# A decoder trunk on one core: turning each tile's expert sum in the ring's banks, copying the tokens of even tiles early, and writing the logistic as half of one plus tanh

## The chip, the cores and the metric

The kernel runs on one core of one Trainium2 chip. Every time here is device time in microseconds (us); where "ns" stands, it is nanoseconds. The time of a kernel is the median of its runs, lower is better, and everything is float32.

## The reference, cut to what matters

Two layers (`DEPTH = 2`), 512 tokens, width 1024. In each layer a mixer of three branches (pooling, state space, attention) is gated by a logistic, projected and added to `x`; then PEER looks up 128 experts for every token and adds their weighted sum.

```python
for l in range(DEPTH):
    h = rmsnorm(x, norm1_g[l])
    z = h @ w_in[l]                    # pool | ssm | q | k | v | 3 branch gates
    ...
    g = jax.nn.sigmoid(gate_logits).reshape(B, L, N_BRANCHES, D)
    merged = g[:, :, 0] * y_pool + g[:, :, 1] * y_ssm + g[:, :, 2] * y_attn
    x = x + merged @ w_out[l]
    h2 = rmsnorm(x, norm2_g[l])
    x = x + peer_ffn(h2, peer_wq[l], peer_k1[l], peer_k2[l], peer_u[l], peer_v[l])
return rmsnorm(x, final_g)

# inside the state space branch
y = jax.nn.gelu(y.reshape(B, L, SSM_WIDTH))
val, gate = jnp.split(y @ w_glu, 2, axis=-1)
return val * jax.nn.sigmoid(gate)

# inside peer_ffn, for each chunk of 128 tokens: 8 heads x 16 experts
a = jnp.einsum('cd,ckd->ck', hx, u_tab[e])
return jnp.einsum('ck,ckd->cd', g * jax.nn.gelu(a), v_tab[e])
```

## The kernel before

**Stages and tiles.** The work is cut into four stages (`STAGES`; `u` in the names of items: layer `u // 2`, 256 tokens each) and eight tiles of 128 tokens (tile `2u` and `2u + 1` belong to stage `u`). A stage is a list of items: `squares` and `mean` (RMS norm), projections (`ssm_u`, `q`, `k`, `v`, `pool_u`), attention (`att_*`), the state space (`ssm_x`, `ssm_y`), `glu_gate`/`glu_val`, `branch`/`gate` (12 pairs: one projection of a branch and one of its gate logits), `out`, and the query: `wq` and `score` for 8 heads, `top` and `settle` on VectorE (the 16 best experts of a head, in 22 steps), and `htok`, which turns the normed tokens from columns to rows.

**Picks.** A tile has 128 picks. For each, GpSimd issues an indirect DMA that gathers a row of 2048 numbers for each of the 128 tokens (1 MB) into one of `NR = 8` row buffers; VectorE forms the dot product with the tokens (L2143; the tokens stand in PSUM banks 6 and 7, `TOKEN_BANK`); after each two picks ScalarE applies gelu (L1480) and VectorE multiplies by the softmax share (L2154). Then the second half of the row is summed with this weight: on TensorE (L1182, two matmuls of 512 columns with a diagonal that ScalarE makes, L1462) into PSUM banks 4 and 5 (`SUM_BANK`), or, for some odd picks, on VectorE (L1838) into `tile_sum`. The end of the sum frees the row buffer, and the next gather into that buffer waits for this.

**The plan.** `make_plan` writes the order of all engines before the kernel is built: slot by slot, at most one dot product (`u`) and one sum (`v`), and beside them as many steps of items as a budget per engine allows (`SLOT_US` = 2.6 with a pick in the slot, `FREE_US` = 2.0 without). These budgets decide the order only. Each engine then runs its list in order and waits on semaphores. Items on TensorE that write PSUM take banks 0 to 3 in turn (`RINGED`, the ring).

**Between two tiles.** After pick 127 of a tile, item `drain` runs in three parts: VectorE adds the banks 4 and 5 to `tile_sum` (L2116, L2118; `sum_joined`), TensorE turns `tile_sum` back into the same two banks with 8 transposes (L964; `sum_turned`), and VectorE adds them to `x` (L2125; `x_home`). The first sum of the next tile on TensorE waits for `x_home`, since it writes the banks that L2125 reads:

```python
if k == 0 and tile:
    pe.wait_ge(x_home, 2 * tile)
```

The planner likewise lets no sum of a tile start before the tile ahead has gone through all three parts.

**Tokens.** All four `htok` items of a stage stand at the end of its query, behind the eighth `score`; from stage 1 on they also wait until every dot product of the stage ahead is planned. `t = 0` is copied straight into banks 6 and 7 (L1394), `t = 1` into `h_tok` in SBUF (L1401), from where `hload` takes it over at the odd tile.

## Time and profile before

| what | value |
|---|---|
| median of 3 runs | 3542.54 us (3542.4 to 3544.26) |
| the profiled execution's own time | 3546.33 us |
| its span | 3544.5 us |
| TensorE busy | 3030.0 us, 85% of the span |
| VectorE busy | 2715.3 us, 77% |
| ScalarE busy | 1061.7 us, 30% |
| bytes moved by DMA | 1299.16 MB, of which gathers 1087.72 MB |
| loads of a ScalarE table | 270 |

The span runs from the first to the last instruction of the profiled execution. A busy share is a mean over the whole span, through stages with different limits; which resource sets the pace of a stretch is read from the windows below. "DMA share" in a window is the mean busy share of the core's 16 DMA engines; it reaches 1.01 to 1.02 where they are never idle.

### The profile page before, as it was taken

The numbers are of one execution on the slowest core, as the hardware profiler recorded it, in microseconds if no ns is written. First come the engines' busy times: TensorE is split into PE (matmuls) and PEld (weight loads), VectorE is DVE, ScalarE is ACT, GpSimd is POOL, SyncE is SP. The second block draws the span as 40 slices with busy tenths as digits, with TensorE's granted clock in tenths as the row PEclk, the third lists the DMA queues.
The fourth block names the chain that finished last, engine by engine and source line by source line (L and its number), as shares of the span: only waits on it lengthen the run. The fifth ranks groups of instructions, "written<-read, shape, count | busy, mean of one in ns | idle before, by whom it ended". The sixth has DMA issues, their size and how long they took to land.

```text
span 3544.5 us, 37294 instructions
## 1 busy us (share of the span) xinstructions
PE 3030.0 (85%) x11036; PEld 1952.5 (55%) x11036; DVE 2715.3 (77%) x6651; ACT 1061.7 (30%) x2433; POOL 1048.3 (30%) x1090
## 2 busy tenths in 40 slices
PE   8999989889999689788998679888998777777775
PEld 7788766456766356355775347445776422223222
DVE  6575698987668798889767888888867989855555
ACT  2341143334322143343322233333421233221111
POOL 1010023332223332333223333333223333333332
PEclk9999999999999789989999889999999989999997
DMA  4335589999999999999999999999999999999997
GB/s 175 119 125 207 203 345 410 413 405 361 403 406 412 375 370 418 406 398 376 408 400 406 398 367 417 412 398 385 395 409 404 391 370 421 421 419 381 420 421 288
DMA packets 214343, 1299.16 MB, mean 367 GB/s; under 512 B 23872, under 2 KB 28352, under 8 KB 82944
## 3 DMA queue, kind: packets, MB, share of 16 engines
q0 software_dynamic: 151504, 1087.72, 75.8%
q1 hardware_dynamic: 62640, 209.06, 15.3%
q8 instruction: 91, 1.49, 0.2%
q14 instruction: 108, 0.88, 0.1%
HBM read 1282.01 MB, written 14.68 MB: 366 GB/s over the span
## 4 chain that ended last, share of the span: by engine, by line
PE 49%; DMA 23%; DVE 20%; issue 5%; ACT 3%; POOL 0%; DVEq 0%; ACTq 0%; POOLq 0%
DMA heap<-table_uv,heap 23%; PE ps L952 22%; PE ps L1182 17%; DVE heap L2143 8%; PE ps L1119 4%; DVE heap L1838 2%; PE ps L1012 2%; ACT heap L1462 1%; PE ps L1063 1%; PE ps L1069 1%; PE ps L1103 1%; DVE temp L2009 1%; PE ps L1081 0%; PE ps L993 0%; DVE rms L1953 0%
## 5 line engine op out<-in xcount | busy, mean ns | idle before, releaser
L1182 PE MATMUL ps<-heap 128*128 128x512 f32 x2792 | 1446.2, 653 | 436.9 <-ACT heap L1462 418.3
L923 POOL DMA_INDIRECT heap<-table_uv,heap x1024 | 1012.4, 989 | 2158.1 <-PE ps L1182 1778.7
L2143 DVE CUSTOM_DVE_ANT_0 heap<-heap,ps 128x1024 f32<-128x1024 f32 x1016 | 1233.8, 1217 | 382.4 <-DMA heap<-table_uv,heap 379.5
L1182 PEld LDWEIGHTS ps<-heap 128*128 128x128 f32 x2792 | 533.5, 202 | 1143.1 <-ACT heap L1462 668.4
L952 PE MATMUL ps<-hT,ring 128*128 128x256 f32 x3840 | 875.8, 383 | 11.3 <-DVE hT L1957 6.3
L952 PEld LDWEIGHTS ps<-hT,ring 128*128 128x128 f32 x3840 | 736.1, 193 | 169.7 <-issue 69.7
L1480 ACT ACTIVATE heap<-heap 128x2 f32<-128x2 f32 x512 | 104.0, 203 | 1505.5 <-DVE heap L2143 1503.1
L1838 DVE SCALAR_TENSOR_TENSOR heap<-heap 128x1024 f32<-128x1024 f32 x319 | 408.1, 1279 | 4.0 <-DVE xT L2066 2.9
L1462 ACT ACTIVATE heap<-ident,heap 128x128 f32<-128x128 f32 x698 | 267.9, 391 | 169.9 <-DVE heap L2154 164.0
L2154 DVE SCALAR_TENSOR_TENSOR heap<-heap 128x2 f32<-128x2 f32 x512 | 111.1, 217 | 182.1 <-ACT heap L1480 175.3
L1480 ACT ACT_TABLE_LOAD x122 | 156.5, 1283 | 5.4
L1119 PE MATMUL ps<-temp,ring 128*128 128x256 f32 x640 | 149.8, 382 | 1.5 <-ACT temp L1334 1.0
L1119 PEld LDWEIGHTS ps<-temp,ring 128*128 128x128 f32 x640 | 121.7, 191 | 26.7 <-issue 10.9
L952 PE MATMUL ps<-temp,ring 128*128 128x256 f32 x512 | 117.3, 388 | 5.9 <-DVE temp L2058 5.9
L952 PEld LDWEIGHTS ps<-temp,ring 128*128 128x128 f32 x512 | 99.3, 195 | 28.9 <-issue 15.5
L1353 ACT ACTIVATE temp<-ps 128x512 f32<-128x512 f32 x48 | 28.7, 598 | 226.8 <-PE ps L952 226.8
L1012 PE MATMUL ps<-ring,hT 128*128 128x256 f32 x384 | 86.4, 380 | 0.0
L2143 DVE DVE_READ_ACCUMULATOR2_ANT heap<- 128x1 f32 x1024 | 84.4, 82 | 0.0
L1287 ACT ACTIVATE temp<-ps 32x512 f32<-32x512 f32 x96 | 56.5, 588 | 88.9 <-PE ps L952 82.9
L1012 PEld LDWEIGHTS ps<-ring,hT 128*128 128x128 f32 x384 | 72.8, 190 | 16.5 <-issue 7.2
L1069 PEld LDWEIGHTS ps<-temp 128*128 128x128 f32 x432 | 64.3, 219 | 29.5 <-issue 28.8
L1416 ACT ACT_TABLE_LOAD x54 | 69.3, 1283 | 3.0
(270 smaller groups left out, 2518.1 us busy)
## 6 DMA issues: line engine op xcount, KB each, us to landing
ring<-weights SPq DMA_DIRECT2D x344, 512.0 KB, 8.5
ring<-ssm_par SPq DMA_DIRECT2D x36, 512.0 KB, 11.9
heap<-table_uv,heap POOLq DMA_INDIRECT x1024, 9.8
ssm_par<-heap POOLq DMA_DIRECT2D x20, 512.0 KB, 5.1
ring<-weights SPq DMA_DIRECT2D x20, 256.0 KB, 7.8
ssm_par<-heap POOLq DMA_DIRECT2D x8, 256.0 KB, 3.9
xT<-x_cm SPq DMA_DIRECT2D x2, 512.0 KB, 5.0
heap<-ssm_bc POOLq DMA_DIRECT2D x2, 512.0 KB, 8.8
```

Source lines behind the costliest of these rows:

```text
L923: pool.indirect_dma_start(rows[:, j, :], None, table_uv, bass.IndirectOffsetOnAxis(expert[:, tile % 2, k:k + 1], 0)).then_inc(row_landed[j ...
L952: mm = pe.matmul(ps[:, b, i * width:(i + 1) * width], piece(u, name, k * P, P), src[:, k, :], start=(k == 0), stop=(k == rows_n - 1))
L1012: mm = pe.matmul(ps[:, b, tt * 256:(tt + 1) * 256], hT[:, k, tt * P:(tt + 1) * P], piece(u, names[k // 4], (k % 4) * 256, 256), start=(k = ...
L1069: mm = pe.matmul(ps[:, b, (j % 4) * P:(j % 4 + 1) * P], srow[:, j * P:(j + 1) * P], weigh_d, start=True, stop=True)
L1119: mm = pe.matmul(ps[:, b, j * N:(j + 1) * N], piece(u, ("branch", mm2, br), (rows_n * j + k) * P, P), src[:, k, :], start=(k == 0), stop=( ...
L1182: mm = pe.matmul(ps[:, SUM_BANK + half, :], diag[:, PE_TURN[v] % DIAGS, :], rows[:, v % NR, D + half * 512:D + (half + 1) * 512], start=(k ...
L1416: act.activation(gate, gate, ACT.Exp, accum_out=gate_s[:, u % 2, h:h + 1]).then_inc(exp_gate, 1)
L1462: act.activation(diag[:, n % DIAGS, :], ident[:], ACT.Copy, scale=w_st[:, g % WIDE, v % GROUP:v % GROUP + 1]).then_inc(diag_ready, 1)
L1480: act.activation(gelu_st[:, n % WIDE, :], act_st[:, n % WIDE, :], ACT.Gelu_apprx_tanh).then_inc(gelued, 1)
L1838: dve.scalar_tensor_tensor(tile_sum, rows[:, v % NR, D:], w, tile_sum, ALU.mult, ALU.add).then_inc(row_free[v % NR], 1)
L2143: dve.tensor_tensor_reduce(row, row, token, 1.0, 0.0, ALU.mult, ALU.add, act_st[:, g % WIDE, pick % GROUP:pick % GROUP + 1]).then_inc(dott ...
L2154: dve.scalar_tensor_tensor(w_st[:, g % WIDE, :], gelu_st[:, g % WIDE, :], share, gates[:, tile % 2, k:k + GROUP], ALU.mult, ALU.mult).then ...
```

## The change

Three edits. The line numbers in the names of order rows are those of the kernel they come from.

**Sums turned in the ring.** `drain` keeps its first part only. Two new items `home` (one for each half) turn `tile_sum` into a bank of the ring, and VectorE adds that bank to `x`. The planner puts them ahead of the next item of the list once the drain is planned. The first sum of the next tile waits for `sum_joined`. `RING_UNITS` and the banks are now known only when the plan is made, and the three `final` items share one bank.

**Early tokens.** `htok` with `t = 0` leaves the list of the query. The planner puts it in once the first `score` is planned (stage 0), or once the last dot products of the stage ahead are near (`u >= 2 * stage * PICKS - 3`) and the second norm is done; its copy on ScalarE waits in a queue of its own for the last of those dot products.

**The logistic.** ScalarE computes tanh(a/2) in place of the logistic of a. VectorE forms (tanh + 1) times the branch, and the factors of a half go into instructions that are there already: the sum of the branches and the addition to `x`.

```diff
-    return out + [("htok", u, t, half) for t in range(2) for half in range(2)]
+    return out + [("htok", u, 1, half) for half in range(2)]
...
     if kind == "squares":
-        return [end("drain", 2 * u - 4 + i) for i in range(2)] if u >= 2 else []
+        home = [end("home", 2 * u - 4 + i, half) for i in range(2) for half in range(2)] if u >= 2 else []
+        return home + ([end("htok", u - 1, t, 1) for t in range(2)] if u else [])
+    if kind == "home":
+        return [end("drain", u)]
...
-        if v < u and (v % PICKS or v == 0 or (("drain", v // PICKS - 1), 2) in done) and v // GROUP * GROUP + GROUP <= u and (v // GROUP * GROUP + GROUP - 1) in end_of \
+        if v < u and (v % PICKS or v == 0 or (("drain", v // PICKS - 1), 0) in done) and v // GROUP * GROUP + GROUP <= u and (v // GROUP * GROUP + GROUP - 1) in end_of \
...
-        while at < len(order) and pe > 0:
+        while pe > 0:
+            if left is None:
+                for stage in waiting_tokens:
+                    if ready([(("score", 0, 0), 0)], s) if stage == 0 else u >= 2 * stage * PICKS - 3 and ready([(("mean", stage, 1), 2)], s):
+                        waiting_tokens.remove(stage)
+                        order[at:at] = [("htok", stage, 0, half) for half in range(2)]
+                    break
+                if homes and ready([(("drain", homes[0]), 0)], s):
+                    order[at:at] = [("home", homes[0], half) for half in range(2)]
+                    homes.popleft()
+            if at == len(order):
+                break
             item = order[at]
-            if item[0] == "htok" and item[1] and u < 2 * item[1] * PICKS:
-                break
...
+        if queue["TOKENS"]:
+            first = 2 * queue["TOKENS"][0][0][1] * PICKS
+            if first == 0 or u >= first and end_of[first - 1] < s:
+                act = run("TOKENS", 100.0, s, slot["ACT"])
...
+                elif kind == "home":
+                    _, tile, half = item
+                    pe.wait_ge(sum_joined, 2 * (tile + 1))
+                    for c in range(4):
+                        mm = pe.transpose(ps[:, b, c * P:(c + 1) * P], tile_sum[:, half * 512 + c * P:half * 512 + (c + 1) * P], ident[:])
+                        if c == 3:
+                            end(mm)
+                        yield
...
                 if k == 0 and tile:
-                    pe.wait_ge(x_home, 2 * tile)
+                    pe.wait_ge(sum_joined, 2 * tile)
...
-                    act.activation(glu_sigmoid, ps[:, b, :], ACT.Sigmoid).then_inc(glu_sig, 1)
+                    act.activation(glu_tanh, ps[:, b, :], ACT.Tanh, scale=0.5).then_inc(glu_sig, 1)
...
-                    act.activation(sig[u][:, n % 2, :], ps[:, b, :], ACT.Sigmoid).then_inc(gate_sig, 1)
+                    act.activation(turn[u][:, n % 2, :], ps[:, b, :], ACT.Tanh, scale=0.5).then_inc(gate_sig, 1)
...
-                        st.step(dve.tensor_tensor(gated[u], ps[:, by, :], sig[u][:, n % 2, :], ALU.mult))
+                        st.step(dve.scalar_tensor_tensor(gated[u], turn[u][:, n % 2, :], 1.0, ps[:, by, :], ALU.add, ALU.mult))
...
-                        dve.tensor_tensor(to, to, gated[u], ALU.add).then_inc(gate_used, 1)
+                        dve.scalar_tensor_tensor(to, gated[u], 0.5 if br == 1 else 1.0, to, ALU.mult, ALU.add).then_inc(gate_used, 1)
...
-                    dve.tensor_tensor(dst, dst, ps[:, b, :].rearrange("p (m t) -> p m t", m=2), ALU.add).then_inc(x_mixed, 1)
+                    dve.scalar_tensor_tensor(dst, ps[:, b, :].rearrange("p (m t) -> p m t", m=2), 0.5, dst, ALU.mult, ALU.add).then_inc(x_mixed, 1)
```

**Where instructions move.** Four pairs of excerpts, each first of before and then of the changed kernel.

TensorE at the end of the first stage's query (L952 `wq`, L1132 `score`, L1141 `htok`, L993 the next norm, L1182 the sum of a pick), before:

```order
190 L952 MATMUL ps<-hT,ring 128x256 x16
191 L1132 MATMUL ps<-keysT,temp 128x128 x4
192 L952 MATMUL ps<-hT,ring 128x256 x16
193 L1132 MATMUL ps<-keysT,temp 128x128 x4
194 L1141 MATMUL ps<-ident,hT 128x128 x16
195 L993 MATMUL ps<-hT,mean_ones 128x256 x6
196 L1182 MATMUL ps<-heap 128x512 x2
```

Before, all queries of the stage stand ahead of the tokens and of the first sum. TensorE at the second query of the same stage in the changed kernel (L980 `wq`, L1154 `score`, L1163 `htok`, L1212 the sum of a pick):

```order
179 L1154 MATMUL ps<-keysT,temp 128x128 x4
180 L980 MATMUL ps<-hT,ring 128x256 x16
181 L1163 MATMUL ps<-ident,hT 128x128 x8
182 L1154 MATMUL ps<-keysT,temp 128x128 x4
183 L980 MATMUL ps<-hT,ring 128x256 x16
184 L1154 MATMUL ps<-keysT,temp 128x128 x4
185 L980 MATMUL ps<-hT,ring 128x256 x6
186 L1212 MATMUL ps<-heap 128x512 x2
187 L980 MATMUL ps<-hT,ring 128x256 x3
188 L1212 MATMUL ps<-heap 128x512 x2
189 L980 MATMUL ps<-hT,ring 128x256 x3
```

The first tokens are turned behind the second `wq`, and the sums of picks begin inside the fourth `wq`, between pieces of the remaining four.

TensorE from tile 6 to tile 7 (L1182 sum, L964 turning the sum, L974 the final norm), before:

```order
1125 L1182 MATMUL ps<-heap 128x512 x248
1126 L964 MATMUL ps<-ident,heap 128x128 x8
1127 L1182 MATMUL ps<-heap 128x512 x8
1128 L974 MATMUL ps<-hT,mean_ones 128x128 x8
1129 L1182 MATMUL ps<-heap 128x512 x226
```

The eight transposes stand ahead of the next tile's sums. The same place in the changed kernel (L1212 sum, L1171 `home`, L996 the final norm):

```order
1185 L1212 MATMUL ps<-heap 128x512 x248
1186 L1171 MATMUL ps<-ident,heap 128x128 x5
1187 L1212 MATMUL ps<-heap 128x512 x2
1188 L1171 MATMUL ps<-ident,heap 128x128 x3
1189 L1212 MATMUL ps<-heap 128x512 x8
1190 L996 MATMUL ps<-hT,mean_ones 128x128 x8
1191 L1212 MATMUL ps<-heap 128x512 x220
```

A whole sum now lies between the pieces of `home`; on the engine's list the sums of the next tile no longer stand behind `x_home`.

VectorE at the same place (L2143 a dot product and its read-out, L2118 the join, L2125 the addition to `x`, L2154 the weights), before:

```order
5323 L2143 ISA heap<-heap,ps 128x1024
5324 L2143 ISA heap 128x1
5325 L2118 COPY heap<-ps 128x512 x2
5326 L2154 SCALAR_TENSOR_TENSOR heap<-heap 128x2
5327 L2143 ISA heap<-heap,ps 128x1024
5328 L2143 ISA heap 128x1
5329 L2125 TENSOR_TENSOR xT<-xT,ps 128x4x128 x2
5330 L2143 ISA heap<-heap,ps 128x1024
5331 L2143 ISA heap 128x1
```

The join and the addition have one dot product between them. The same place in the changed kernel (L2172, L2147, L2153, L2183):

```order
5318 L2172 ISA heap<-heap,ps 128x1024
5319 L2172 ISA heap 128x1
5320 L2147 COPY heap<-ps 128x512 x2
5321 L2183 SCALAR_TENSOR_TENSOR heap<-heap 128x2
5322 L2172 ISA heap<-heap,ps 128x1024
5323 L2172 ISA heap 128x1
5324 L2172 ISA heap<-heap,ps 128x1024
5325 L2172 ISA heap 128x1
5326 L2153 TENSOR_TENSOR xT<-xT,ps 128x4x128
```

The join stands where it stood, and the addition comes in two halves, one slot or more later.

ScalarE in the gates of stage 1 (L1353 the gate's function, L1480 gelu, L1462 the diagonal), before:

```order
416 L1353 ACT_TABLE_LOAD
417 L1353 ACTIVATE temp<-ps 128x512
418 L1480 ACT_TABLE_LOAD
419 L1480 ACTIVATE heap<-heap 128x2
420 L1462 ACTIVATE heap<-ident,heap 128x128
421 L1353 ACT_TABLE_LOAD
422 L1353 ACTIVATE temp<-ps 128x512
423 L1480 ACT_TABLE_LOAD
424 L1480 ACTIVATE heap<-heap 128x2
```

Each gate has a table load ahead of it and one behind it. The same place in the changed kernel (L1383, L1510, L1492):

```order
414 L1383 ACTIVATE temp<-ps 128x512
415 L1510 ACTIVATE heap<-heap 128x2
416 L1492 ACTIVATE heap<-ident,heap 128x128
417 L1510 ACTIVATE heap<-heap 128x2
418 L1492 ACTIVATE heap<-ident,heap 128x128
419 L1383 ACTIVATE temp<-ps 128x512
420 L1510 ACTIVATE heap<-heap 128x2
```

The gate and the gelu stand beside each other with no load between. Over the whole kernel the list of ScalarE holds 194 table loads, 270 before.

## Rows read from the trace of the kernel before

**Rows 1.** The page: the 40 slices, busy tenths and rate of the DMA engines.

```profile
DMA  4335589999999999999999999999999999999997
GB/s 175 119 125 207 203 345 410 413 405 361 403 406 412 375 370 418 406 398 376 408 400 406 398 367 417 412 398 385 395 409 404 391 370 421 421 419 381 420 421 288
```

**Rows 2.** Windows: busy us (instructions) of each engine, TensorE clock, DMA share, GB/s.

```profile
395.00:475.00 80.00, 65.94 (x284) 49.81 (x283) 75.23 (x268) 21.45 (x54) 13.76 (x15) 0.94 0.67 258
475.00:825.00 350.00, 320.09 (x1224) 203.43 (x1223) 310.26 (x775) 136.03 (x310) 117.14 (x116) 0.95 1.01 411
...
825.00:855.00 30.00, 23.78 (x103) 15.17 (x102) 25.48 (x68) 12.25 (x26) 8.10 (x9) 0.89 0.80 300
855.00:1250.00 395.00, 343.15 (x1242) 237.39 (x1240) 282.54 (x567) 95.44 (x207) 118.34 (x120) 0.92 0.99 396
1250.00:1280.00 30.00, 23.44 (x63) 12.47 (x64) 24.49 (x66) 12.36 (x25) 9.26 (x10) 0.70 0.75 283
...
1645.00:1675.00 30.00, 25.87 (x99) 17.56 (x98) 28.46 (x83) 7.86 (x18) 8.16 (x8) 0.86 0.81 314
...
2065.00:2095.00 30.00, 22.14 (x53) 10.64 (x52) 23.80 (x55) 12.80 (x26) 9.39 (x10) 0.77 0.81 313
...
2455.00:2485.00 30.00, 23.57 (x95) 15.81 (x94) 23.99 (x62) 9.98 (x21) 7.41 (x8) 0.83 0.81 307
...
2865.00:2895.00 30.00, 21.73 (x59) 10.54 (x57) 24.86 (x67) 12.62 (x25) 8.86 (x10) 0.89 0.88 348
...
3195.00:3225.00 30.00, 23.06 (x61) 11.06 (x60) 17.96 (x37) 7.80 (x21) 8.85 (x9) 0.77 0.79 304
```

**Rows 3.** Timeline around the change from tile 6 to tile 7: start, us, instruction, idle.

```profile
3201.14 0.94 POOL L923 DMA_INDIRECT heap<-table_uv,heap  x1 [3.57 <-PE ps L1182]
3202.75 1.28 DVE L2118 COPY heap<-ps 128x512 f32<-128x512 f32 x2
...
3204.09 1.97 PE L964 MATMUL ps<-ident,heap 128*128 128x128 f32 x8 [3.22 <-DVE heap L2118]
3206.09 1.29 DVE L2125 TENSOR_TENSOR xT<-xT,ps 128x512 f32<-128x512 f32 x2 [0.67 <-PE ps L964]
...
3207.53 6.25 PE L1182 MATMUL ps<-heap 128*128 128x512 f32 x7 [1.47 <-DVE xT L2125]
...
3211.55 0.95 POOL L923 DMA_INDIRECT heap<-table_uv,heap  x1 [9.47 <-PE ps L1182]
```

**Rows 4.** Timelines where picks begin: the gather queue, then VectorE's first dot product.

```profile
393.08 1.04 POOL L923 DMA_INDIRECT heap<-table_uv,heap  x1 [52.25 <-DVE heap L1947]
...
455.58 0.94 POOL L923 DMA_INDIRECT heap<-table_uv,heap  x1 [52.56 <-PE ps L1182]
...
447.08 1.21 DVE L2143 CUSTOM_DVE_ANT_0 heap<-heap,ps 128x1024 f32<-128x1024 f32 x1
```

**Rows 5.** DMA issues: count, KB each, median us from issue to landing.

```profile
heap<-table_uv,heap POOLq DMA_INDIRECT x1024, 9.8
```

**Rows 6.** Groups by line: busy us, mean ns of one, idle before, releasers.

```profile
L923 POOL DMA_INDIRECT heap<-table_uv,heap x1024 | 1012.4, 989 | 2158.1 <-PE ps L1182 1778.7 <-DVE heap L1838 245.7 <-issue 77.5
L2143 DVE CUSTOM_DVE_ANT_0 heap<-heap,ps 128x1024 f32<-128x1024 f32 x1016 | 1233.8, 1217 | 382.4 <-DMA heap<-table_uv,heap 379.5 <-DVE stats L2009 0.4 <-DVE temp L1763 0.4
...
L1838 DVE SCALAR_TENSOR_TENSOR heap<-heap 128x1024 f32<-128x1024 f32 x319 | 408.1, 1279 | 4.0 <-DVE xT L2066 2.9 <-DVE temp L2047 0.5 <-DVE heap L2154 0.2
...
L1480 ACT ACT_TABLE_LOAD x122 | 156.5, 1283 | 5.4
L2154 DVE SCALAR_TENSOR_TENSOR heap<-heap 128x2 f32<-128x2 f32 x512 | 111.1, 217 | 182.1 <-ACT heap L1480 175.3 <-DVE stats L2009 2.4 <-DVE carry L1767 1.0
...
L1353 ACT ACT_TABLE_LOAD x43 | 55.2, 1283 | 1.2 <-ACT temp L1320 0.3 <-ACT temp L1274 0.2
...
L1957 DVE SCALAR_TENSOR_TENSOR hT<-xT,vec,rms 128x256 f32<-128x256 f32 x64 | 29.0, 497 | 0.3
...
L2053 DVE TENSOR_TENSOR temp<-ps,temp 128x512 f32<-128x512 f32 x32 | 22.0, 688 | 15.6 <-ACT temp L1353 12.7 <-PE ps L952 1.7 <-issue 0.5
```

More of the change, by code:

```diff
@@ L180 @@
 RINGED = ("masks", "mean", "ssm_u", "ssm_x", "ssm_y", "q", "k", "v", "att_s", "att_p", "att_o", "pool_u", "mix", "glu_gate", "glu_val",
-          "branch", "gate", "out", "wq", "score", "htok", "tb", "wt")
+          "branch", "gate", "out", "wq", "score", "htok", "tb", "wt", "home")
 def weight_of(item, part):
@@ L200, in weight_of @@
             "pb": (44, .2), "pd": (8, .6), "ptb": (18, .55), "pca": (24, .55), "ptab": (75, .3), "wt": (4, .29),
[L201 removed]
+            "drain": (2, .7), "home": (1, .7), "final": (9, .5)}.get(kind, (1, .3))
 def final_part(kind):
@@ L433, in enqueue @@
             return
-        if eng == "DVE" and item[0] == "drain":
+        if eng == "DVE" and item[0] in ("drain", "home"):
             eng = "DRAIN"
+        elif eng == "ACT" and item[0] == "htok" and item[2] == 0:
+            eng = "TOKENS"
         elif eng == "DVE" and item[0] in ("top", "settle"):
@@ L467, in make_plan @@
     s = 0
-    while at < len(order) or v < TILES * PICKS or any(queue.values()) or shut or finals:
+    while at < len(order) or v < TILES * PICKS or any(queue.values()) or shut or finals or homes:
         slot = {"u": None, "v": None, "PE": [], "ACT": [], "DVE": []}
@@ L491, in make_plan @@
             tokens += 2
-        while finals and ready([(("drain", FINALS[finals[0]][0]), 2)] + prior(("final", finals[0])), s):
+        while finals and ready([(("home", FINALS[finals[0]][0], half), 1) for half in range(2)] + prior(("final", finals[0])), s):
             enqueue(("final", finals.popleft()), 0, s)
@@ L514, in make_plan @@
                     break
-                if item in UNIT and bank_before(UNIT[item]) is not None:
-                    if not ready([bank_holder(bank_before(UNIT[item]))], s):
+                if item[0] in RINGED:
+                    before = bank_before(len(units))
+                    if before is not None and not ready([bank_holder(units[before])], s):
                         break
+                    units.append(item)
                 left = weight_of(item, 0)[0]
@@ L1833, in sum_pick @@
                     if tile:
-                        dve.wait_ge(sum_turned, tile)
+                        dve.wait_ge(tiles_done, UNIT[("home", tile - 1, 1)] + 1)
                     dve.tensor_scalar(tile_sum, rows[:, v % NR, D:], w, None, ALU.mult).then_inc(row_free[v % NR], 1)
```

124 lines of the change are left out of this document (61 added, 63 removed).

## The prediction

> **What bounds the kernel now.** I read the page first. From the seventh slice on the DMA engines stand at 9 tenths or more and move about 400 GB/s [rows 1]; TensorE is busier on average (85%), but its share says nothing about who waits. The windows settle it: from 475 to 825 us the DMA share is 1.01 at 411 GB/s while TensorE is busy 320 and VectorE 310 of 350 us [rows 2]. GpSimd's gather queue waits for a row buffer to come free, behind the sums on TensorE (1778.7 us in all), and VectorE waits 379.5 us for rows that have not landed [rows 6]. That is a loop of eight buffers round a saturated transfer: a gathered pick is 1087.72 / 1024 = 1.06 MB, or 2.58 us at 411 GB/s, and nothing that makes an engine faster inside such a stretch shortens it. So time can only be won where the DMA share falls below 1.01. I price that as (1.01 - share) x length:
>
> - 395 to 475 us, where the picks begin: 0.34 x 80 = 27.2 us [rows 2].
> - Around the seven changes of tile, 30 us each with shares 0.80, 0.75, 0.81, 0.81, 0.81, 0.88 and 0.79: 6.3 + 7.8 + 6.0 + 6.0 + 6.0 + 3.9 + 6.6 = 42.6 us [rows 2].
> - Between them little: 0.02 x 395 = 7.9 us from 855 to 1250, none from 475 to 825 [rows 2]. Nothing in the diff works on that.
>
> Together about 70 us that the change can reach. Before 395 us there are no gathers, and the rate is low [rows 1]; that part is TensorE and VectorE work which keeps its order.
>
> **Early tokens: the start.** The first gather is issued at 393.08, eight fill the buffers, and the ninth waits 52.56 us, until 455.58. The first dot product runs at 447.08 only, because it needs the tokens in banks 6 and 7, and these stand behind the eighth `score` [rows 4]. In the changed plan (I counted its slots) the first dot product comes 30 slots earlier, at 203 instead of 233, one slot behind `settle` of head 0, and the sums lie between the remaining `wq` pieces. No transfer is removed; gathers move forward, and the weights of the `wq` pieces still have to come. So the most this gives is the idle transfer time, 27.2 us, and not 30 slots. Against it: the first dot product now stands on VectorE right behind head 0 and waits for the first row to land, 9.8 us [rows 5], and the tops of heads 1 to 7 stand behind it, on an engine that was busy 75.2 of those 80 us [rows 2]. So VectorE is nearly a bound there itself. What it can put off are the tops of tile 1: their `settle` of head 0 comes 108 slots ahead of its first use before and 45 in the changed plan, and from 475 to 825 VectorE has 350 - 310.3 = 39.7 us free [rows 2] to take them in. I take 27.2 - 9.8 = 17 us. Bounds: 27 if the head work hides the landing, and 5 if VectorE can put nothing off and only its own idle time (80 - 75.2) comes back.
>
> **Sums turned in the ring: seven changes of tile.** At the last of them the join (L2118) ends at 3204.03, the eight transposes and the addition follow until 3207.38, and the next tile's first sum starts at 3207.53. The gather queue pauses from 3201.14 to 3211.55, 10.4 us where 2.58 is the pace [rows 3]. In the changed kernel that sum needs the join alone: 3.5 us earlier, 7 x 3.5 = 24.5 us as it stands. The transposes (1.97 us) and additions (1.29 us) are still paid, on engines with room in the following slots, and the norm of the next stage behind them is not urgent. What stays: the join still waits for the last sum and stands behind a dot product; it ends at 3204.03; seven matmuls of a sum took 6.25 us there [rows 3], so one sum of two takes 1.8 us, the first buffer is free at 3205.8, and the pause is 4.7 us, 2.1 over the pace. 42.6 - 7 x 2.1 = 28 us gained, a little more than the 24.5, since the plan also drops slots without a dot product after the start (13 before, 4 now: 2, 1 and 1 ahead of tiles 2, 4 and 6). I take 28. Bounds: 42, all of it, and 12, half of the 24.5, if the ring's in-order `home` pieces or late weights take the place of `x_home`.
>
> **The logistic.** Of 270 table loads 76 go. One takes 1283 ns [rows 6], so ScalarE saves 97.5 us of 1061.7. It was 30% busy. Most of the loads that go lie in the gates of stages 1 to 3, where the transfer is saturated, and there I cost them at nothing: what hides them is the row that has not landed. They shorten VectorE's wait for gelu (175.3 us in all [rows 6]), which helps it keep up. Before 395 us ten loads go (19 table loads up to the first head's exponential, 9 now); VectorE waited 12.7 us for a gate's function in the whole run [rows 6], and TensorE covers most of that. I take 2 us, between 0 and 10. On VectorE 104 instructions of 128x512 become `scalar_tensor_tensor`. The trace has that form at 128x256 with 497 ns and 128x1024 with 1279 ns, which by a straight line is 758 ns at 512, against 688 for the plain one [rows 6]: 0.07 x 104 = 7.3 us, hidden in the merges, and no more than those 7 us where nothing covers it.
> The Trainium skill (ScalarE: Activation LUTs, What ACT_TABLE_LOAD costs) puts a switch of table at 1283 ns of load and about 1380 ns of drain. The trace agrees with the load; by the page's sum ScalarE would be given back 76 x 2.66 = 202 us rather than 97.5, and my total would stay as it is, since neither lies on the path. Another page (DMA: Bandwidth & Descriptors, Where 436 GB/s comes from) says that for loads from HBM a limit of about 358 GB/s binds and not the fabric's 435. If that were so, 1299.16 MB would need 3629 us and no gap could be worth anything; the windows at 411 GB/s contradict it.
>
> **Sum.** 17 + 28 + 2 = 47 us. The profiled execution took 3546.33 us, 1.8 us more than its span and 3.8 more than the median; from the median, 3542.5 - 47 = 3495 us.
>
> **Rivals.**
>
> - *Almost all idle time goes.* The gathers at the start hide the landing, and at a change of tile the eight buffers bridge the join: 27 + 42 + 2 to 10 gives 3463 to 3471. For it: VectorE has free time behind the start. Against it: the pause of 4.7 us at each tile, worked out above, and VectorE's 75 of 80. Below 3480: 0.17.
> - *The start gives back little.* VectorE is the bound from 395 to about 500; dot products moved forward push head work back, and what was gained shows up as lower DMA share later. Then 5 + 28 - 2, 3511, and with the boundaries at their low end 3525. For it: 75.2 of 80. 3511 to 3535: 0.17.
> - *No change*, within 0.2% (7 us, about what a measurement of this kernel can tell from none): both terms near their low ends and something lost elsewhere. 0.04.
> - *Slower: the experts of tiles 2, 4 and 6 come too late.* With the picks 29 further on when the second query starts (pick 228 instead of 199), `settle` of head 0 is planned 18 slots ahead of its first use instead of 46 at tile 2 (33 and 37 instead of 46 and 44 at tiles 4 and 6). A gather cannot be issued without it, so all eight buffers would stand empty. A slot is worth about 3 us (3105 us from 395 to 3500 over some 1040 slots); 18 slots are 54 us, of which the eight buffers ahead need 8 x 2.58 = 21. The queue starves only if the query comes over 33 us later than planned, and the change becomes slower when more than 47 + 7 = 54 us is lost this way, 18 us at each of three tiles. Against it: VectorE is busy 282.5 of the 395 us ahead of tile 2, and the share there is 0.99 [rows 2]. 0.07.
> - *The likeliest*, 3480 to 3511, 0.55.
>
> **How the numbers follow.** Faster by over 0.2% is 0.55 + 0.17 + 0.17 = 0.89, the same 0.04, slower 0.07. The low bounds sum to 17 us (3525) and the high ones to 80 (3462). I give 3460 to 3525, which leaves out most of no change, slower, and a sliver on either side, together about 0.18.
>
> **What would show it.** Right: the first dot product about 10 us behind the first gather, near 403 to 406, and no 50 us gap in the gather queue; a DMA share of 0.85 to 0.95 in the 80 us after the first gathers; at each change of tile a pause of 4 to 6 us in place of 10.4, with the first sum waiting for L2145 or L2147 and not for the addition; 194 table loads, none ahead of gates in a merge except behind another set; the stretches between at 1.01 still. Wrong: DMA share below 0.95 in the 100 us ahead of tile 2, 4 or 6, with the gather queue waiting for the expert indices; VectorE without free time up to 800 us and rows that wait for it; or TensorE waiting at `home` while sums queue behind it. If the total lands at 3495 but the start gave 30 or the boundaries 15, my terms were wrong even so.

## The result and the profile after

| kernel | median (us) | runs from | to |
|---|---|---|---|
| before | 3542.47 | 3533.72 | 3544.26 |
| after | 3431.61 | 3429.2 | 3435.11 |

The ratio is 0.9693, 95% interval 0.9675 to 0.9711: faster by 111 us, where 47 were forecast and 82 was the end of the range. The direction was right; the size was 2.4 times the forecast, and even the rival "almost all idle time goes" (3463 to 3471) stopped short of it. The profiled execution took 3431.73 us.

The page of the changed kernel, the lines that answer to [rows 1, 5, 6]:

```profile
DMA  5335699999999999999999999999999999999997
GB/s 181 115 128 199 245 418 407 417 410 404 409 405 416 419 404 414 406 399 408 417 410 419 419 395 417 407 416 390 416 408 419 413 410 419 410 420 399 421 421 300
...
L951 POOL DMA_INDIRECT heap<-table_uv,heap x1024 | 1004.3, 981 | 2051.6 <-PE ps L1212 1542.7
...
L2172 DVE CUSTOM_DVE_ANT_0 heap<-heap,ps 128x1024 f32<-128x1024 f32 x1016 | 1231.4, 1217 | 297.6 <-DMA heap<-table_uv,heap 292.8
...
L1510 ACT ACT_TABLE_LOAD x90 | 115.5, 1283 | 3.7
...
heap<-table_uv,heap POOLq DMA_INDIRECT x1024, 11.4
```

Of the 33 slices from the seventh to the 39th thirteen were below 400 GB/s [rows 1] and four are now; the lowest was 361 and is 390. VectorE waits 292.8 us for rows (379.5 before). And one number went up: the median time from issue to landing of a gather, from 9.8 to 11.4 us. From the issue and landing times, 3.3 gathers were in flight on average before and 3.9 now. Each takes longer while the total moves faster; that line turned out to be the key to the missing 64 us (111 less the 47 forecast).

Windows of the changed kernel, columns as in [rows 2]: the start, the stretches of tile 0 and of tiles 1 to 2, and the seven changes of tile.

```profile
390.00:470.00 80.00, 72.36 (x287) 50.51 (x286) 62.81 (x180) 24.82 (x58) 27.61 (x29) 0.98 1.00 407
470.00:785.00 315.00, 281.52 (x1054) 179.40 (x1053) 279.21 (x711) 125.96 (x287) 100.82 (x102) 0.94 1.01 411
785.00:815.00 30.00, 26.99 (x99) 14.44 (x98) 24.44 (x47) 6.63 (x19) 12.18 (x11) 1.00 1.00 396
815.00:1180.00 365.00, 343.66 (x1356) 245.37 (x1355) 293.69 (x666) 93.05 (x213) 115.03 (x118) 0.99 1.01 412
1180.00:1210.00 30.00, 28.09 (x124) 20.42 (x123) 28.93 (x80) 10.92 (x26) 7.49 (x8) 1.00 0.97 385
1575.00:1605.00 30.00, 23.89 (x64) 11.47 (x65) 24.46 (x60) 9.04 (x23) 10.31 (x11) 0.89 1.00 393
1975.00:2005.00 30.00, 21.72 (x66) 11.33 (x65) 25.61 (x66) 12.93 (x28) 10.46 (x11) 0.83 0.91 359
2360.00:2390.00 30.00, 25.39 (x90) 13.63 (x89) 22.55 (x61) 13.78 (x29) 9.23 (x9) 0.89 0.90 348
2755.00:2785.00 30.00, 23.36 (x64) 11.74 (x64) 26.13 (x76) 13.21 (x28) 9.27 (x10) 0.94 0.99 395
3085.00:3115.00 30.00, 24.03 (x68) 11.56 (x68) 16.95 (x32) 8.85 (x25) 9.66 (x10) 0.89 0.89 352
```

Read the last two columns against [rows 2]. The start went from 0.67 at 258 GB/s to 1.00 at 407: next to no idle transfer is left there. At the changes 283 to 348 GB/s became 348 to 396. And from 815 to 1180 the rate is 412 where the same tile had 396 before, with a share of 0.99 then and 1.01 now. The share moved by 2 hundredths, the rate by 4%.

**The same time by rate.** Both kernels move the same bytes, and windows of 2.5 us with a share of 1 or more average 417 GB/s before and 419 now; I take 418 as full (the last two tiles, behind the last weights, reach 417 to 422). So each stretch can be charged (418 - rate) / 418 x length, summed over windows of 2.5 us between the same gathers (gathers 0 to 40 are the start, eight gathers before to 22 after the first of a tile are its change):

| stretch | before | after | gain | my term |
|---|---|---|---|---|
| start | 32.5 | 1.2 | 31 | 17 |
| seven changes of tile | 70.6 | 23.9 | 47 | 28 |
| the stretches between | 56.6 | 23.1 | 33 | 0 |
| all (with both ends) | 162 | 49 | 113 | 47 |

These 113 us are nearly all of the 115 by which the spans of the two traces differ; the first gather comes 2.5 us earlier. So the question is only why the transfer is fuller, above all in the stretches on which, as I wrote, nothing in the diff works.

The timeline of the changed kernel at the last change, which answers to [rows 3]:

```profile
3092.02 0.94 POOL L951 DMA_INDIRECT heap<-table_uv,heap  x1 [2.04 <-PE ps L1212]
3095.02 1.28 DVE L2147 COPY heap<-ps 128x512 f32<-128x512 f32 x2
3096.45 5.96 PE L1212 MATMUL ps<-heap 128*128 128x512 f32 x8 [4.70 <-DVE heap L2147]
...
3100.47 0.94 POOL L951 DMA_INDIRECT heap<-table_uv,heap  x1 [7.52 <-PE ps L1212]
3102.24 0.71 PE L1171 MATMUL ps<-ident,heap 128*128 128x128 f32 x5
```

The first sum waits for the join (L2147) as forecast, 0.15 us behind its end; the transposes (L1171) come 6 us later, between sums. The pause of the gather queue is 3100.47 - 3092.02 = 8.45 us, not the forecast 4.7. Over the seven changes the longest pauses of the queue sum to 70.6 us before and 50.6 now.

What the edit was to remove, it did remove. From the end of the join to the next tile's first sum the seven changes took 3.9, 4.7, 3.7, 4.7, 4.9, 4.8 and 3.5 us before, 30.3 in all, and take 0.15 each now, with 1.4 at tile 2, 2.3 in all: 28 us less.

### The profile page after: what moved, and what is told of

Same layout as the page of the kernel before. It is cut to its first block, busy times and chain, and to the rows that moved or that the text cites. A ratio compares the mean times of both kernels' runs of the same rounds, so it can differ in the third digit from the quotient of the medians.

```text
span 3429.6 us, 37392 instructions
## 1 busy us (share of the span) xinstructions
PE 2991.7 (87%) x11096; PEld 1939.1 (57%) x11096; DVE 2686.1 (78%) x6636; ACT 990.4 (29%) x2372; POOL 1038.9 (30%) x1090
## 4 chain that ended last, share of the span: by engine, by line
PE 47%; DMA 25%; DVE 19%; issue 5%; ACT 3%; POOL 0%; DVEq 0%; ACTq 0%; POOLq 0%
DMA heap<-table_uv,heap 25%; PE ps L980 21%; PE ps L1212 16%; DVE heap L2172 8%; PE ps L1141 4%; PE ps L1034 2%; DVE heap L1868 2%; PE ps L1125 1%; ACT heap L1492 1%; PE ps L1085 1%; PE ps L1091 1%; DVE temp L2039 1%; PE ps L1103 1%; PE ps L1015 1%; DVE heap L2183 0%
## 5 line engine op out<-in xcount | busy, mean ns | idle before, releaser
L1212 PE MATMUL ps<-heap 128*128 128x512 f32 x2852 | 1434.4, 637 | 380.0 <-ACT heap L1492 359.7
L2172 DVE CUSTOM_DVE_ANT_0 heap<-heap,ps 128x1024 f32<-128x1024 f32 x1016 | 1231.4, 1217 | 297.6 <-DMA heap<-table_uv,heap 292.8
L1212 PEld LDWEIGHTS ps<-heap 128*128 128x128 f32 x2852 | 535.5, 199 | 1056.2 <-ACT heap L1492 589.3
L980 PE MATMUL ps<-hT,ring 128*128 128x256 f32 x3840 | 873.9, 382 | 11.0 <-DVE hT L1987 6.0
L980 PEld LDWEIGHTS ps<-hT,ring 128*128 128x128 f32 x3840 | 732.6, 192 | 174.2 <-issue 76.2
L1510 ACT ACTIVATE heap<-heap 128x2 f32<-128x2 f32 x512 | 104.0, 203 | 1327.9 <-DVE heap L2172 1323.2
L1868 DVE SCALAR_TENSOR_TENSOR heap<-heap 128x1024 f32<-128x1024 f32 x304 | 389.0, 1280 | 0.8 <-DVE heap L2183 0.8
L1492 ACT ACTIVATE heap<-ident,heap 128x128 f32<-128x128 f32 x713 | 282.0, 396 | 307.6 <-DVE heap L2183 298.3
L2183 DVE SCALAR_TENSOR_TENSOR heap<-heap 128x2 f32<-128x2 f32 x512 | 110.2, 215 | 168.9 <-ACT heap L1510 160.4
L1141 PE MATMUL ps<-temp,ring 128*128 128x256 f32 x640 | 150.5, 384 | 1.5 <-ACT temp L1364 1.0
L1141 PEld LDWEIGHTS ps<-temp,ring 128*128 128x128 f32 x640 | 121.9, 192 | 26.9 <-issue 11.0
L980 PE MATMUL ps<-temp,ring 128*128 128x256 f32 x512 | 115.5, 383 | 7.8 <-DVE temp L2088 7.8
L1510 ACT ACT_TABLE_LOAD x90 | 115.5, 1283 | 3.7
L980 PEld LDWEIGHTS ps<-temp,ring 128*128 128x128 f32 x512 | 98.1, 192 | 30.2 <-issue 17.4
L1383 ACT ACTIVATE temp<-ps 128x512 f32<-128x512 f32 x48 | 28.7, 597 | 289.8 <-PE ps L980 289.8
L2172 DVE DVE_READ_ACCUMULATOR2_ANT heap<- 128x1 f32 x1024 | 84.9, 83 | 0.0
L1446 ACT ACT_TABLE_LOAD x62 | 79.5, 1283 | 2.7
## 6 DMA issues: line engine op xcount, KB each, us to landing
ring<-ssm_par SPq DMA_DIRECT2D x36, 512.0 KB, 11.4
heap<-table_uv,heap POOLq DMA_INDIRECT x1024, 11.4
```

Source lines behind the costliest of these rows:

```text
L980: mm = pe.matmul(ps[:, b, i * width:(i + 1) * width], piece(u, name, k * P, P), src[:, k, :], start=(k == 0), stop=(k == rows_n - 1))
L1141: mm = pe.matmul(ps[:, b, j * N:(j + 1) * N], piece(u, ("branch", mm2, br), (rows_n * j + k) * P, P), src[:, k, :], start=(k == 0), stop=( ...
L1212: mm = pe.matmul(ps[:, SUM_BANK + half, :], diag[:, PE_TURN[v] % DIAGS, :], rows[:, v % NR, D + half * 512:D + (half + 1) * 512], start=(k ...
L1446: act.activation(gate, gate, ACT.Exp, accum_out=gate_s[:, u % 2, h:h + 1]).then_inc(exp_gate, 1)
L1492: act.activation(diag[:, n % DIAGS, :], ident[:], ACT.Copy, scale=w_st[:, g % WIDE, v % GROUP:v % GROUP + 1]).then_inc(diag_ready, 1)
L1510: act.activation(gelu_st[:, n % WIDE, :], act_st[:, n % WIDE, :], ACT.Gelu_apprx_tanh).then_inc(gelued, 1)
```

## The experiments

All twelve medians beside the kernel before, ratios with their 95% interval. "Lag" is counted in the written plan: by how many slots the sums of a tile (`v`) stand behind its dot products (`u`), tile 0 to 7.

| kernel | median | ratio | lag of tiles 0 to 7 | landing (us) |
|---|---|---|---|---|
| before | 3542.5 | 1 | 3 4 3 4 3 4 3 4 | 9.8 |
| e1 logistic alone | 3537.06 | 0.9977 (0.9965 to 0.9989) | as before | 10.1 |
| e4 tokens alone | 3533.44 | 0.9976 (0.9961 to 0.9991) | 3, then 4 in seven | 9.1 |
| e6 after, lag 4 | 3508.07 | 0.9894 (0.9845 to 0.9943) | 4 in all | 9.1 |
| e7 before, lag 3 | 3498.54 | 0.9871 (0.9845 to 0.9896) | 3 in all | 11.0 |
| e3 ring alone | 3471.82 | 0.9777 (0.9745 to 0.9809) | 3 in all | 10.9 |
| e5 after, late start | 3464.75 | 0.9775 (0.9746 to 0.9804) | 3 in all | 11.0 |
| e8 tokens and lag 3 | 3458.01 | 0.9764 (0.9735 to 0.9792) | 3 in all | 11.2 |
| e2 after, old logistic | 3431.22 | 0.9671 (0.9646 to 0.9696) | 3 in all | 11.2 |
| after | 3431.61 | 0.9693 (0.9675 to 0.9711) | 3 in all | 11.4 |
| e9 after, lag 2 | 3448.07 | 0.9745 (0.9731 to 0.9758) | 2 in all | 12.3 |
| e10 after, 7 buffers | 3482.88 | 0.9832 (0.981 to 0.9854) | 3 in all | 9.1 |
| e11 7 buffers, lag 2 | 3465.11 | 0.9786 (0.9764 to 0.9807) | 2 in all | 10.2 |
| e12 9 buffers, 4 weight pieces | 3697.5 | 1.0444 (1.042 to 1.0468) | 3 in all | 12.1 |

The experiments came in four rounds (e1 to e4, e5 to e8, e9 to e11, e12), in which the kernel before took 3542.3, 3546.0, 3540.1 and 3541.4 us. So differences between kernels of different rounds are good to some 6 us only; the ratios are each to the kernel before of the same round.

### The parts of the change, one by one

**e1: the logistic alone**, put into the kernel before.

```diff
-act.activation(sig[u][:, n % 2, :], ps[:, b, :], ACT.Sigmoid).then_inc(gate_sig, 1)
+act.activation(turn[u][:, n % 2, :], ps[:, b, :], ACT.Tanh, scale=0.5).then_inc(gate_sig, 1)
...
-dve.tensor_tensor(to, ps[:, by, :], sig[u][:, n % 2, :], ALU.mult).then_inc(gate_used, 1)
+dve.scalar_tensor_tensor(to, turn[u][:, n % 2, :], 1.0, ps[:, by, :], ALU.add, ALU.mult).then_inc(gate_used, 1)
```

> The kernel before with the logistic alone changed: the plan is the same slot for slot, 76 or so table loads of 1.283 us leave ScalarE. Theory A (the loads lie off the path, because a saturated transfer sets the pace wherever gates stand): 3533 to 3545 us, no difference from before. Rival B (the loads lengthen the loop from dot product over gelu and weights to the sum that frees a row buffer, and in stretches that are not quite saturated this sets the pace): 20 to 35 us faster than before, 3507 to 3522.

3537.06 us, 5 us less by the median and 0.23% or 8 us by the ratio: just over what can be told from nothing, for an edit that takes 88 table loads and 1061.7 - 949.3 = 112 us off ScalarE.

**e2: the changed kernel with the old logistic**, the same lines the other way.

> The changed kernel with the logistic put back as it was before; ring and early tokens stay. Theory A: 3430 to 3438 us, as the changed kernel. Rival B: 20 to 35 us slower than the changed kernel, 3450 to 3467, and the lost time lies where gates and gathers run side by side.

3431.22 against 3431.61, and the intervals of the ratios overlap: nothing that can be told. On top of the other two parts the logistic shows no price and no worth.

**e3: the ring alone.** `home` as in the change, all four `htok` items back behind the eighth `score`.

```diff
-    return out + [("htok", u, 1, half) for half in range(2)]
+    return out + [("htok", u, t, half) for t in range(2) for half in range(2)]
...
-    homes, waiting_tokens = deque(range(TILES)), deque(range(STAGES))
+    homes, waiting_tokens = deque(range(TILES)), deque()
```

> The kernel before with the sums turned in the ring alone (tokens and logistic as before). By the gather times of the two traces the seven changes of tile gave about 54 us: Theory A expects 3480 to 3500 us. My prediction had 28 us for this: 3510 to 3518. If the edits only work together (the ring gives something only when VectorE has been relieved), it stays above 3520.

3471.82: the ring alone brings 71 us, where my term was 28 and its bound 42, and more than the 42 to 62 of the expectation.

**e4: the tokens alone**, with the three-part `drain` and the wait for `x_home` as before.

```diff
-    homes, waiting_tokens = deque(range(TILES)), deque(range(STAGES))
+    homes, waiting_tokens = deque(), deque(range(STAGES))
...
-                    pe.wait_ge(sum_joined, 2 * tile)
+                    pe.wait_ge(x_home, 2 * tile)
```

> The kernel before with the early tokens alone (drain in its three parts, logistic as before). By the gather times the start gave 38 to 45 us and kept it: Theory A expects 3497 to 3507 us. My prediction had 17 us: 3523 to 3528. If VectorE gives the early start back later, it lies between 3525 and 3542.

3533.44: only 9 us, though the start is won in full. Its ninth gather is issued at 409.8 (455.6 before), 46 us ahead. That lead then melts: 38 us at gather 120, 26 at 376, 20 at 632, 15 at the last one. So 23 us are lost behind tile 0: something in this kernel runs slower there than in the kernel before.

**e5: the changed kernel, with the start of the kernel before** (stage 0 alone has its tokens behind the eighth `score`).

```diff
-    homes, waiting_tokens = deque(range(TILES)), deque(range(STAGES))
+    homes, waiting_tokens = deque(range(TILES)), deque(range(1, STAGES))
```

> The changed kernel, but the tokens of stage 0 alone stand behind the eighth score again (the tokens of stages 1 to 3 stay early, ring and logistic as changed). If the early start is kept when the sums are turned in the ring, this costs what the start gave: 31 us of missing transfer up to gather 40, so 3462 to 3472 us. If the start is given back later, as with the early tokens alone, it costs 10 us or less: under 3442.

3464.75, 33 us over the changed kernel (29 by the ratios), as expected: the worth of the start where nothing eats it. It is nearly all of the 32.5 us that the rate charges to the start.

The parts don't add up. Ring and tokens by themselves give 71 + 9 = 80, together (e2) 111. And the ring's 71 are too many for pauses that shrank by 2 us each (e3's seven pauses sum to 55.0 us, 70.6 before).

### The hidden lag

The melting lead of e4 led me to count the plans. The sums of a tile may start only when the planner has `drain` behind them; then each slot takes at most one dot product and one sum, so sums that start late stay late for all 128 picks of the tile. In the plan of before every odd tile has its sums 4 slots behind the dot products and every even tile 3; in e4 it is 4 in seven tiles; with the sums turned in the ring it is 3 in all. A slot more means that each row buffer is held one slot longer, so that, by this theory, one gather fewer is in flight during the whole tile.

**e6: the changed kernel with lag 4 in all tiles**, and nothing else.

```diff
-                and s - end_of[v // GROUP * GROUP + GROUP - 1] >= 2 + v % GROUP:
+                and s - end_of[v // GROUP * GROUP + GROUP - 1] >= 3 + v % GROUP:
```

> The changed kernel with every sum planned one slot later behind its dot product: four slots in all eight tiles in place of three, nothing else touched. New theory (the wait at a change of tile left the sums a slot further behind for the whole next tile, each row buffer is held a slot longer, and eight buffers no longer keep the transfer full): 25 to 50 us slower than the changed kernel, 3455 to 3480, with the lost transfer in the stretches between the changes of tile. Rival (the lag costs nothing, what counts are the pauses at the changes themselves): 3430 to 3440.

**e7: the kernel before with lag 3 in all tiles**, one constant. The drain, its wait and the start are untouched.

```diff
-LAG = 4
+LAG = 3
```

> The kernel before with LAG 3 instead of 4: the drain, its waits and the tokens stay, but behind a change to an odd tile the plan skips one dot product more, so that the sums are three slots behind in all tiles instead of three and four in turn. New theory: the stretches in odd tiles fill, 15 to 28 us faster than before, 3514 to 3527 us. Rival (the ring filled these stretches by letting other work pass): no faster than before, 3538 to 3550.

e6 loses 76 us of the 111 (its runs spread from 3489 to 3522), e7 wins 44 us with a kernel that has none of the three parts of the change. Both went the way of the theory and beyond its range (25 to 50 us lost, 15 to 28 won): I had the direction, not the size. Both kernels in the stretch behind tile 0, e6 first (the changed kernel has 1.01 and 412 there), with its row of gathers:

```profile
815.00:1180.00 365.00, 339.20 (x1336) 241.75 (x1335) 284.09 (x626) 80.26 (x201) 117.85 (x113) 0.98 1.00 401
...
heap<-table_uv,heap POOLq DMA_INDIRECT x1024, 9.1
```

and e7, where [rows 2] has 0.99 and 396 and [rows 5] 9.8:

```profile
855.00:1250.00 395.00, 341.84 (x1256) 235.87 (x1255) 291.23 (x605) 107.25 (x221) 118.62 (x124) 0.94 1.00 407
...
heap<-table_uv,heap POOLq DMA_INDIRECT x1024, 11.0
```

The share moves by a hundredth in each pair and the rate by 3%, up with the shorter lag and down with the longer one. By rate, e7 wins 162 - 111 = 51 us (its traced execution is 53 us shorter than that of before): 29 in the stretches between, 21 at the changes of tile, none at the start.

The gathers in flight can be counted from their issue and landing times. Means over each tile, without its change (from gather 22 of the tile, in tile 0 from gather 40, to eight before the next):

| tile | 0 | 1 | 2 | 3 | 4 | 5 | 6 | 7 |
|---|---|---|---|---|---|---|---|---|
| before, lag | 3 | 4 | 3 | 4 | 3 | 4 | 3 | 4 |
| before, in flight | 3.74 | 2.89 | 3.70 | 2.99 | 3.62 | 2.93 | 4.46 | 3.48 |
| before, GB/s | 411 | 397 | 408 | 403 | 410 | 401 | 421 | 419 |
| e7, in flight | 3.68 | 3.46 | 4.13 | 3.70 | 3.79 | 3.41 | 4.51 | 4.51 |
| e7, GB/s | 411 | 408 | 415 | 412 | 407 | 411 | 419 | 422 |
| after, in flight | 3.63 | 3.56 | 3.67 | 3.86 | 3.85 | 3.60 | 4.50 | 4.53 |
| after, GB/s | 410 | 412 | 408 | 416 | 413 | 414 | 417 | 422 |

In the kernel before, every tile at lag 4 has 0.7 to 1.0 gather fewer in flight than the tile ahead of it. In tiles 1, 3 and 5 its rate is lower too, and there the whole gain between the changes lies: by rate 41 us were missing in these three tiles and 9 are now, against 17 and 15 in tiles 0, 2 and 4, whose lag stayed. Tile 7 shows the limit of the rule: the last weights are loaded at 2759 us, and behind them 3.48 in flight still move 419 GB/s.

**e8: the tokens alone (e4) with `LAG = 3`.**

> The kernel with the early tokens alone, with LAG 3. In its plan with LAG 4 the sums stand four slots behind in seven of eight tiles, with LAG 3 in none. New theory: the early start is no longer given back, 3490 to 3503 us (3533.4 with LAG 4). Rival (it is VectorE's work pushed back that gives the start away): 3525 to 3540.

3458.01 us, below the expected 3490 to 3503, and at equal lag the tokens are worth 3498.54 - 3458.01 = 40.5 us, not 9. In e4 the early tokens had pushed three more tiles (2, 4 and 6) to lag 4, and 31 of their 40 us went with it.

So the change can be walked in steps, each from one kernel of the table to the next:

| step | from | to | gain |
|---|---|---|---|
| lag 3 in all tiles | 3542.5 | 3498.5 (e7) | 44 |
| early tokens | 3498.5 | 3458.0 (e8) | 40.5 |
| sums in the ring | 3458.0 | 3431.2 (e2) | 27 |
| logistic | 3431.2 | 3431.6 | 0 |

Worked from the ratios, the four are 46, 38, 33 and -8 us; so much is their size known. By another path they agree: e3 is the first and third step, 44 + 27 = 71, and measured 71; e3 to e2 is the second, 40.6. Of the second step 33 us are stage 0's tokens (e5 to the changed kernel). The 7 us from e3 to e5, which would be those of the later stages and the logistic, are 1 by the ratios and not clear of noise. The third step fits the waits: between the join and the first sum e2 has 24 us less than e8.

### How far it goes: shorter lag, fewer and more buffers

**e9: the changed kernel with lag 2** (`>= 1 + v % GROUP` in the line of e6). **e10: with seven row buffers.** **e11: both.**

```diff
-NR = 8
+NR = 7
```

> The changed kernel with every sum planned one slot earlier: two slots behind its dot product. With lags of 4 and 3 slots the changed kernel took 3508 and 3432 us, and 49 us of missing transfer are left at 3. Theory: a slot less frees each buffer earlier still, but the transfer is nearly full, so 5 to 25 us faster than the changed kernel, 3407 to 3427. Rival (gelu, weights and diagonal then come so close on each other that ScalarE, VectorE and TensorE wait in their order): 3440 us or more.

> The changed kernel with seven row buffers in place of eight, lag 3. If what the lag costs is a row buffer held a slot longer, taking one of eight buffers away must cost about as much as a slot of lag: 3490 to 3530 us, with a median of about 9 us from issue to landing. If the lag costs time through the order of the engines and not through buffers, seven buffers cost less than 20 us: under 3452.

> Seven row buffers and the sums two slots behind. If a buffer and a slot are worth the same, they cancel: 3425 to 3450 us. If they are separate costs, it stays near the kernel with seven buffers and lag 3.

A buffer less costs 51 us (e10; I had expected 58 to 98, and under 20 if buffers were not the matter), and then a shorter lag gives 18 of them back (e11). Lag and buffers pay in part the same bill, but a slot doesn't buy back a buffer: that would have been 3425 to 3450, and e11 has 3465.11. In e10 VectorE stands 411.4 us for rows, 297.2 in the changed kernel:

```profile
DVE heap L2172 <- DMA heap<-table_uv,heap: 411.4, 415, 6.4
```

With eight buffers lag 2 is slower, by 16 us (e9), where I had expected 5 to 25 us less. The chain of waits by kind (total us, count, median), the changed kernel first:

```profile
ACT heap L1492 <- DVE heap L2183: 298.3, 329, 3.4
...
DVE heap L2172 <- DMA heap<-table_uv,heap: 297.2, 319, 6.6
```

and e9:

```profile
ACT heap L1492 <- DVE heap L2183: 376.4, 512, 3.5
DVE heap L2183 <- ACT heap L1510: 204.0, 246, 9.5
DVE heap L2172 <- DMA heap<-table_uv,heap: 249.1, 283, 4.4
```

VectorE waits less for rows (249.1), as more are in flight (4.1 on average, 3.9 in the changed kernel; landing 12.3 us), but the weight of a sum is now wanted as soon as it can exist: ScalarE's diagonal waits for it 512 times (329 in the changed kernel), and VectorE 204.0 us for gelu (160.4, in this row of the changed kernel's page):

```profile
L2183 DVE SCALAR_TENSOR_TENSOR heap<-heap 128x2 f32<-128x2 f32 x512 | 110.2, 215 | 168.9 <-ACT heap L1510 160.4
```

The likely reading is that the loop through gelu has become the bound that the buffers were, but no run separates it. 3 is the best of the three lags here.

**e12: nine row buffers.** To make room the ring of weight pieces went from six to four.

```diff
-RING = 6
+RING = 4
...
-NR = 8
+NR = 9
```

> The changed kernel with nine row buffers, lag 3; the memory for the ninth comes from the ring of weight pieces, four in place of six. From seven to eight buffers was worth 51 us, and about 49 us of missing transfer are left, of which a ninth buffer can fill the part that is not start, norms or weights. Theory: 5 to 25 us faster than the changed kernel, 3407 to 3427. Rival (weights arrive late with only four pieces ahead, before the gathers begin above all, and TensorE waits): 3440 us or more, with the first gather later than 390.5 us.

3697.5 us, 266 over the changed kernel. The row of the projections in e12, beside 11.0 us of idle time in the changed kernel:

```profile
L980 PE MATMUL ps<-hT,ring 128*128 128x256 f32 x3840 | 916.0, 394 | 142.3 <-DMA ring<-weights 129.7 <-DVE hT L1987 6.0 <-DVEq L2080 5.0
```

and its window over the start and tile 0:

```profile
390.00:800.00 410.00, 340.81 (x1231) 220.16 (x1232) 318.96 (x832) 139.88 (x325) 122.10 (x123) 0.89 0.95 375
```

TensorE now waits 129.7 us for weights, sums queue behind it, and the gathers fall to 375 GB/s. This says nothing of what a ninth buffer is worth: the space was taken from the other consumer of the same transfer. It stays open. No kernel of the twelve beats the changed one by more than noise; e2 equals it.

## Why the prediction was wrong

**The step that failed** is "Between them little: 0.02 x 395 = 7.9 us from 855 to 1250, none from 475 to 825 [rows 2]. Nothing in the diff works on that", and with it the ceiling, "Together about 70 us that the change can reach". The diff does work on it. The wait for three parts of `drain` was in two places, in the kernel (`x_home`) and in the planner's condition for `v`. I costed the one in the kernel and took the one in the planner for its shadow. It had shifted the sums of four whole tiles by a slot. That is 44 us by e7, of which my forecast had none: 0.7 to 1.0 gather fewer in flight in tiles 1, 3, 5 and 7, and 397 to 403 GB/s in the first three of them. The rows spoke for it, too: the windows had 396 GB/s from 855 to 1250 against 411 from 475 to 825 [rows 2], and I read the shares, 0.99 and 1.01, as nearly full. I had counted the changed plan's slots as well, without comparing `u - v`.

**Pricing by share.** (1.01 - 0.99) x 395 is 7.9 us; by rate the same row gives (418 - 396) / 418 x 395 = 20.8. For the seven changes the windows of [rows 2] give 54 us by rate instead of my 42.6. The share fell late here and the rate first. This mistake hid the one above.

**The start**, 17 forecast, 33 measured (e5) and 31 by rate: the mechanism was right, the size was not, and it lies above the upper bound of 27 too. The bound was low by the pricing (32.5 by rate). The subtraction, "27.2 - 9.8", was wrong in itself. From the changed kernel, where the picks begin:

```profile
390.54 1.04 POOL L951 DMA_INDIRECT heap<-table_uv,heap  x1 [51.01 <-DVE heap L1977]
...
398.95 1.22 DVE L2172 CUSTOM_DVE_ANT_0 heap<-heap,ps 128x1024 f32<-128x1024 f32 x1 [6.63 <-DMA heap<-table_uv,heap]
...
408.61 0.94 POOL L951 DMA_INDIRECT heap<-table_uv,heap  x1 [8.31 <-PE ps L1212]
```

VectorE does wait 6.63 us for the first row, 8.4 us after the gather's issue; but seven gathers are in flight meanwhile, and the transfer is busy. A landing is a delay and no idle transfer. That VectorE was "nearly a bound" (75.2 of 80 us) fell as well: it is busy 62.81 of 80 now. The head work in these 80 us fell from 49 to 24 us: it was put off, as I had said it could be.

**The changes of tile**, 28 forecast, 27 measured at equal lag (e8 to e2; 33 by the ratios). The mechanism is right: the 28 us between join and first sum are gone. The working of the 28 is not, and that it came out is luck. The pause at the last change is 8.45 us and not 4.7, for two reasons. I took "seven matmuls of a sum" and then "one sum of two"; in the trace a sum is four matmul records (2852 records for 713 diagonals on ScalarE), and at the granted clock of 0.50 (the 1.2 GHz level), where TensorE stood right behind 4.70 us of idle time, one starts every 0.85 us, so the first buffer came free about 3.8 us behind the first matmul and not 1.8. Later in the same tile, at 1.00 (2.4 GHz), they start every 0.43 us. And I let the join end 2.9 us behind the last gather, as before; it now ends 4.3 behind it. The pauses stayed longer than I thought, while the 42.6 us from which I took them off were too low by the pricing (54 by rate), and the two errors cancel. The dip that is left (348 to 396 GB/s) is where the join and this slow first sum are: at the last change 4.28 us to the end of the join and about 4 of the sum make up the 8.45. The sign "a pause of 4 to 6 us" holds at one change of seven (5.5; the others have 6.3 to 8.7).

**The logistic**, 2 forecast, 0 on top of the rest and 5 to 8 alone: within its bounds. Table loads fell to the forecast number, L1510 from 122 to 90, and the loads that went were not on the path. The 7.3 us that I put on VectorE for `scalar_tensor_tensor` were not there either: the 104 new instructions of 128x512 take 684 to 692 ns, as the plain ones did, and not the 758 of my straight line.

**The rivals.** "Experts of tiles 2, 4 and 6 come too late" didn't occur: 412 GB/s up to tile 2. "The start gives back little" was wrong for the whole change, but e4 is what it described (a lead won at the start and lost as lower rate later); only the cause was the lag and not VectorE. None of the rivals had a gain over 80 us, as all shared the ceiling. Right were the signs "first dot product near 403 to 406" (398.95, 8.4 us behind its gather) in kind, the first sum waiting for L2147, and the stretches between at 1.01; the start's share came out over its sign (1.00, where 0.85 to 0.95 was forecast).

**What is argued and not shown.** That a slot of lag holds back nearly one gather is shown, by the count per tile and by the landing times (with eight buffers 9.1 us at lag 4, 9.8 where it alternates, 10.9 to 11.4 at 3, 12.3 at 2). Why the rate falls with it only while weights share the transfer, and not in tile 7, is not shown, nor why at lag 2 more gathers in flight move less. It is not separated how much of the 27 us of the ring is the shorter wait and how much the plan's slots without a dot product (13 before, 4 now): e8 has 14 of them, so both lie inside those 27.

## What to carry to other kernels

Where a fixed number of buffers feeds a transfer, the thing to count is how long a buffer is held: compare issue and release of each buffer in both plans, in the middle of a stretch and not only at the place of the edit, because a wait of a few microseconds ahead of a chain of one step per slot is never caught up and is paid at every step. Price a transfer that seems full by its rate against the full windows of the same run, and not by its busy share. And when the parts of a change measured alone don't sum to the whole, look for a setting that more than one of them moves; a single constant in the old kernel (`LAG`) was worth 44 of the 111 us.
